# Choosing each expert's tokens from four shorter lists and merging them in pairs

**Profile.** The page is one execution under the profiler, slowest core; times in us unless marked ns, Lnnn a source line. Parts: engine busy times, 40 slices in busy tenths (PEclk is TensorE's granted clock), DMA queues, the critical chain, the costliest instruction groups (busy, mean ns, idle before and its releaser), DMA issues. The chain is left out here.

```text
span 3080.7 us, 33698 instructions
## 1 busy us (share of the span) xinstructions
PE 2841.2 (92%) x13072; PEld 2310.5 (75%) x13072; DVE 1684.3 (55%) x1861; ACT 1352.7 (44%) x1324; POOL 225.1 (7%) x258
## 2 busy tenths in 40 slices
PE   6998989898899399999999999999999999999992
PEld 5777777787677377777877877877778778778771
DVE  4455555543233755655655566556556555665562
ACT  5233333322243245454554555554545545545442
POOL 2010101010100110000000000000000000000001
PEclk9999999999999599999999999999999999999996
DMA  4000000004732456565665665665656656656645
GB/s 133 14 18 28 18 28 18 28 31 144 242 127 89 154 201 218 219 237 197 232 221 208 238 222 207 226 223 218 231 206 231 223 206 238 225 204 228 211 164 181
DMA packets 66293, 515.08 MB, mean 167 GB/s; under 512 B 7952, under 2 KB 8592, under 8 KB 41648
## 3 DMA queue, kind: packets, MB, share of 16 engines
q1 hardware_dynamic: 47952, 449.41, 40.0%
q0 software_dynamic: 18272, 64.74, 7.2%
HBM read 473.57 MB, written 40.89 MB: 167 GB/s over the span
## 5 line engine op out<-in xcount | busy, mean ns | idle before, releaser
L1325 DVE TENSOR_TENSOR big_lo<-ew_raw,big_hi 128x4096 fp32r<-128x4096 f32 x191 | 845.1, 4425 | 483.3 <-ACT big_hi L1265 483.3
L1265 ACT CAST big_hi<-ew_raw 128x4096 fp32r<-128x4096 f32 x192 | 697.5, 3633 | 104.2 <-PE p_bank L1443 91.5
L1439 PE MATMUL s_bank<-big_hi,x_parts 128*128 128x512 f32 x1024 | 404.8, 395 | 1.4 <-DVE x_parts L1334 1.4
L1443 PE MATMUL p_bank<-big_lo,x_parts 128*128 128x512 f32 x1024 | 399.3, 390 | 0.0
L1441 PE MATMUL s_bank<-big_lo,x_parts 128*128 128x512 f32 x1024 | 399.3, 390 | 0.0
L1440 PE MATMUL s_bank<-big_hi,x_parts 128*128 128x512 f32 x1024 | 399.2, 390 | 0.0
L1442 PE MATMUL p_bank<-big_hi,x_parts 128*128 128x512 f32 x1024 | 398.8, 389 | 0.0
L45 PE MATMUL bank<-big_hi,w_hi 128*128 128x512 f32 x576 | 240.7, 418 | 6.6 <-DMA lb<-in_lb_params 6.3
L47 PE MATMUL bank<-big_hi,w_lo 128*128 128x512 f32 x576 | 229.8, 399 | 0.0
L46 PE MATMUL bank<-big_lo,w_hi 128*128 128x512 f32 x576 | 229.8, 399 | 0.0
L1439 PEld LDWEIGHTS s_bank<-big_hi,x_parts 128*128 128x128 f32 x1024 | 192.5, 188 | 43.0 <-issue 1.6
(11 more groups left out here) (217 smaller groups left out, 3928.1 us busy)
## 6 DMA issues: line engine op xcount, KB each, us to landing
ew_raw<-in_expert_weights SPq DMA_DIRECT2D x192, 2048.0 KB, 7.7
w_raw<-in_w_heads SPq DMA_DIRECT2D x48, 256.0 KB, 2.9
tab<-in_tables POOLq DMA_DIRECT2D x20, 512.0 KB, 5.7
x_in<-in_x SPq DMA_DIRECT2D x12, 512.0 KB, 4.1
raw_d<-mixer_y SPq DMA_DIRECT2D x24, 256.0 KB, 3.4
x_d<-in_x POOLq DMA_DIRECT2D x12, 512.0 KB, 4.8
residual<-x_d POOLq DMA_DIRECT2D x12, 512.0 KB, 2.9
ffn_in<-h_d POOLq DMA_DIRECT2D x12, 512.0 KB, 2.9
```

What stands on the lines that cost most here:

```text
L1265: nc.scalar.copy(w_hi[:, c % RING], raw[:, c % RAW]).then_inc(hi_done, 1)
L1325: nc.vector.tensor_tensor(w_lo[:, c % RING], raw[:, c % RAW], w_hi[:, c % RING].bitcast(F32), ALU.subtract).then_inc(lo_done, 1)
L1439: nc.tensor.matmul(s_bank[i][:], operand[:, t, S_HI], hi, start=a, stop=False)
L1443: last = nc.tensor.matmul(p_bank[i][:], operand[:, t, P_BOTH], lo, start=False, stop=b)
```

**Old kernel.**

- median of 3 runs: 3081.16 us (3079.77 to 3086.99)
- span of the profiled execution: 3080.7 us
- busy: TensorE, VectorE, ScalarE, GpSimd: 2841.2, 1684.3, 1352.7, 225.1 us
- output phase: about 819 to 1045 us
- choosing in the experts phase: 1045 to 1074 us
- TensorE's mean granted clock, whole span: 0.959

**Task.**

```python
def expert_choice_ffn(h, w_router, w_gate, w_up, w_down):
    n_tok = bsz * seq
    cap = 2 * n_tok // N_EXPERTS            # 128 sample tokens, 64 prompt tokens
    affinity = jax.nn.softmax((xt @ w_router).astype(jnp.float32), axis=-1)
    g, idx = lax.top_k(affinity.T, cap)     # per expert
    xe = xt[idx]
    he = jax.nn.silu(xe @ w_gate) * (xe @ w_up)
    ye = (he @ w_down) * g[..., None]
    out = zeros.at[idx].add(ye)
```

**Change tried.** The sample's affinities form two lists of 512 tokens (experts at rows 0 and 32), the prompt's two of 256 (rows 64 and 96). A list is transposed and copied into `table` once its tiles are through: at tile 4, tile 8, tile 10 and after the last tile. Rounds are placed by `PAUSES` (after the residual's add, after the normalisation, after the softmax). Each list gives its full count of best tokens, and `merge_lists` combines two sorted lists by comparing the first with the second reversed. The experts phase keeps the fourth list's eight rounds and the prompt's merge.

```diff
-EARLY_ROUNDS = (2, 1, 1, 1, 1, 1, 1, 1, 1)
+LISTS = ((0, 4, 0), (4, 4, 32), (8, 2, 64), (10, 2, 96))
+LIST_ROWS = 96 + NE
+PAUSES = ((0, 0, 0),) * 4 + ((1, 1, 2),) * 4 + ((2, 2, 2),) * 2 + ((2, 2, 1), (3, 4, 0))
...
+def merge_lists(then, nc, best, where, first, second, count, rows, merged, spare):
+    top, at = merged
+    later_top, later_at, is_first = (x[rows, 0:count] for x in spare)
+    then(nc.vector.tensor_copy(top[rows, 0:count], best[list_rows(first), 0:count]))
+    then(nc.vector.tensor_copy(at[rows, 0:count], where[list_rows(first), 0:count]))
+    then(nc.vector.tensor_copy(later_top, best[list_rows(second), count - 1::-1]))
+    then(nc.vector.tensor_scalar(later_at, where[list_rows(second), count - 1::-1], float(LISTS[first][1] * P), None, ALU.add))
+    then(nc.vector.tensor_tensor(is_first, top[rows, 0:count], later_top, ALU.is_ge))
+    then(nc.vector.tensor_tensor(top[rows, 0:count], top[rows, 0:count], later_top, ALU.max))
+    then(nc.vector.tensor_tensor(at[rows, 0:count], at[rows, 0:count], later_at, ALU.subtract))
+    then(nc.vector.tensor_tensor(at[rows, 0:count], at[rows, 0:count], is_first, ALU.mult))
+    return nc.vector.tensor_tensor(at[rows, 0:count], at[rows, 0:count], later_at, ALU.add)
...
+        turned_after = {first + tiles: i for i, (first, tiles, _) in enumerate(LISTS) if first + tiles < TT}
...
+                def list_ready(i):
+                    dve.wait_ge(aff_turned, i + 1)
+                    nc.vector.tensor_copy(table[list_rows(i), list_cols(i)],
+                                          rt[list_rows(i), 0:LISTS[i][1]].rearrange("e k t -> e (k t)")).then_inc(aff_copied, 1)
+                    dve.wait_ge(aff_copied, i + 1)
+                    to_do.extend((i, slot) for slot in range(S_SLOTS if i < 2 else P_SLOTS))
+                def rounds(count):
+                    for i, slot in to_do[:count]:
+                        take_best(then, nc, table, best, where, i, slot)
+                        if i == 1 and slot == S_SLOTS - 1:
+                            then(merge_lists(then, nc, best, where, 0, 1, CAP_S, slice(0, NE), merged, spare))
+                    del to_do[:count]
...
                         nc.vector.tensor_tensor(x[:, t % 2, cols], x[:, t % 2, cols], ob[(2 * t + f) % 4][:], ALU.add)\
                             .then_inc(added, 1)
-                    if t > S_TILES:
-                        sample_rounds(3 * (t - S_TILES) - 2)
+                    if t in turned_after:
+                        list_ready(turned_after[t])
+                    rounds(PAUSES[t][0])
                     dve.wait_ge(rooted, t + 1)
...
-                    if t > S_TILES:
-                        sample_rounds(3 * (t - S_TILES) - 1)
+                    rounds(PAUSES[t][1])
                     dve.wait_ge(routed, t + 1)
...
+                    rounds(PAUSES[t][2])
+                list_ready(len(LISTS) - 1)
...
+                def turn_affinities(i):
+                    first, tiles, row = LISTS[i]
+                    pe.wait_ge(soft, first + tiles)
+                    if i >= 1:
+                        pe.wait_ge(aff_copied, i)
+                    for k in range(tiles):
+                        last = nc.tensor.transpose(rt[0:row + NE, k], affinity[:, k, 0:row + NE], ident[:])
+                    last.then_inc(aff_turned, 1)
...
                     if t + 1 < TT:
                         product(t + 1)
+                    if t in turned_after:
+                        turn_affinities(turned_after[t])
                     pe.wait_ge(h_ready, t + 1)
...
-                for i in range(EARLY, S_SLOTS):
-                    take_best(choose, nc, table, best, where, slice(0, ROWS), slice(0, SEQS[1][1]), i)
-                for i in range(S_SLOTS - P_SLOTS, EARLY):
-                    take_best(choose, nc, table, best, where, slice(PROMPT_ROW, ROWS), slice(0, SEQS[0][1]), i)
-                nc.vector.tensor_copy(where_f, where[:]).then_inc(chosen, 1)
+                for slot in range(P_SLOTS):
+                    take_best(choose, nc, table, best, where, len(LISTS) - 1, slot)
+                merge_lists(choose, nc, best, where, 2, 3, CAP_P, slice(PROMPT_ROW, ROWS),
+                            (table[0:ROWS, BLK + CAP_S - CAP_P:BLK + CAP_S], table[0:ROWS, BLK + 2 * CAP_S - CAP_P:BLK + 2 * CAP_S]),
+                            (hp, silu_p, low)).then_inc(chosen, 1)
```

More of the change, by code:

```diff
@@ L36, with list_of, list_rows, list_cols @@
 ROWS, PROMPT_ROW = 48, 32
-EARLY_ROUNDS = (2, 1, 1, 1, 1, 1, 1, 1, 1)
+S_SLOTS, P_SLOTS = CAP_S // 8, CAP_P // 8
+LISTS = ((0, 4, 0), (4, 4, 32), (8, 2, 64), (10, 2, 96))
+LIST_ROWS = 96 + NE
+PAUSES = ((0, 0, 0),) * 4 + ((1, 1, 2),) * 4 + ((2, 2, 2),) * 2 + ((2, 2, 1), (3, 4, 0))
 CHUNKS = 12
+def list_of(t):
+    return next(i for i, (first, tiles, _) in enumerate(LISTS) if first <= t < first + tiles)
+def list_rows(i):
+    return slice(LISTS[i][2], LISTS[i][2] + NE)
+def list_cols(i):
+    return slice(0, LISTS[i][1] * P)
 def three_products(nc, out, w_hi, w_lo, x_hi, x_lo, start, stop):
@@ L897, in _, with take_best @@
                             n += 1
-def take_best(then, nc, table, best, where, rows, cols, slot):
-    at, t = slice(8 * slot, 8 * slot + 8), table[rows, cols]
+def take_best(then, nc, table, best, where, i, slot):
+    rows = list_rows(i)
+    at, t = slice(8 * slot, 8 * slot + 8), table[rows, list_cols(i)]
     then(nc.vector.max(best[rows, at], t))
@@ L917, in output_phase @@
         table, best, where, token_of, gate_of = routing
-        affinity = sb("affinity", [P, KT, ROWS])
+        affinity = sb("affinity", [P, CH, LIST_ROWS])
+        spare = [sb(f"merge_spare{i}", [ROWS, CAP_S]) for i in range(3)]
+        merged = table[0:ROWS, BLK:BLK + CAP_S], table[0:ROWS, BLK + CAP_S:BLK + 2 * CAP_S]
         ORDER = list(range(CH, TT)) + list(range(CH))
@@ L934, in output_phase @@
         lg = pb("lg", [P, NE])
-        rt = pb("rt", [ROWS, 4, P])
+        rt = pb("rt", [LIST_ROWS, CH, P])
         SS, RMS, RSTD, NMAX, SUM, RSUM = range(6)
@@ L1031, in then @@
                     dve.wait_ge(step, own)
-                def sample_rounds(pause):
-                    for i in range(sum(EARLY_ROUNDS[:pause]), sum(EARLY_ROUNDS[:pause + 1])):
-                        take_best(then, nc, table, best, where, slice(0, NE), slice(0, SEQS[1][1]), i)
+                to_do = []
+                def list_ready(i):
[10 more added lines that the diff above has]
+                    del to_do[:count]
                 def split(numbers):
@@ L1074, in _ @@
                     dve.wait_ge(sum_inv, t + 1)
[L1076 to L1089, removed]
+                    first, _, row = LISTS[list_of(t)]
+                    nc.vector.tensor_scalar(affinity[:, t - first, row:row + NE], ex[:], stat[:, RSUM, t:t + 1], None, ALU.mult).then_inc(soft, 1)
+                    rounds(PAUSES[t][2])
+                list_ready(len(LISTS) - 1)
             @block.tensor
@@ L1133, in _ @@
                     last.then_inc(routed, 1)
[L1134 to L1139, removed]
+                turn_affinities(len(LISTS) - 1)
 def experts_phase(nc, weights, identity, h_dram, acc, routing, big_hi, big_lo):
@@ L1172, in experts_phase @@
         hs, hp = sb("hs", [CAP_S, BLK]), sb("hp", [CAP_P, BLK])
-        where_f = hs[0:ROWS, 0:CAP_S]
+        chosen_gate, chosen_token = table[0:ROWS, BLK:BLK + CAP_S], table[0:ROWS, BLK + CAP_S:BLK + 2 * CAP_S]
+        p_slots = slice(CAP_S - CAP_P, CAP_S)
         ys, yp = table, sb("yp", [CAP_P, D])
@@ L1199, in experts_phase @@
         pool_passed = sem("pool_passed")
-        EARLY = sum(EARLY_ROUNDS)
-        S_SLOTS, P_SLOTS = CAP_S // 8, CAP_P // 8
         S_HI, P_BOTH, S_LO = slice(0, P), slice(P, 2 * P), slice(2 * P, 3 * P)
@@ L1448, in _ @@
                 pe.wait_ge(chosen, 1)
-                for i, rows in enumerate((best, where_f)):
+                for i, rows in enumerate((chosen_gate, chosen_token)):
                     nc.tensor.transpose(s_bank[0][:, i * ROWS:(i + 1) * ROWS], rows[:, 0:CAP_S], ident[0:ROWS, 0:ROWS])\
@@ L1553, in encoder @@
             heads_phase(nc, weights, lb_params, out_norm, identity, masks, big_hi, big_lo, y_dram[GROUPS:], u_dram)
-        routing = (sb("table", [P, D]), sb("best", [ROWS, CAP_S]), sb("where", [ROWS, CAP_S], U32),
+        routing = (sb("table", [P, D]), sb("best", [LIST_ROWS, CAP_S]), sb("where", [LIST_ROWS, CAP_S], U32),
                    sb("token_of", [P, NE, 2], U32), sb("gate_of", [P, NE, 2]))
```

**After the run.** Slower: a run takes 0.54% more time than it did.

The changed kernel takes 3098.6 us (median of 4 runs, 3097.96 to 3100.22) against 3082.0 us of the kernel before (median of 4, 3079.77 to 3086.99): slower by 16.6 us. The ratio is 1.0054, 95% interval [1.0040, 1.0068].

A forecast was written before the change was run, and what follows sets the result against it. Where the change acts, VectorE and TensorE were taken to hand one chain back and forth. 3081 + 16.5 (stalls and crowding) + 3.5 (clock) - 8 (tail) = 3093 us; predicted 3092, range 3082 to 3100.

The forecast's parts named there:

- The stalls in three tiles: Output phase, tiles 4, 8 and 10: TensorE stalls about 5.6, 8 and 7.5 us behind the list's transposes, copy, rounds and normalisation.
- What the kernel before lost there: Output phase, tiles 9 and 10 of the old kernel: about 9.5 us of stalls, set against 26 us, leaving 16.5 lost.
- The 1 us each for tiles 5 to 7 and for the last tile: Output phase: crowding adds 1 us in tiles 5 to 7 together and 1 us in the last tile.
- Crowding in tile 9: Output phase, tile 9: crowding adds about 3 us.
- TensorE's clock: Output phase: idle stretches lower TensorE's granted clock; two more of them add 3.5 us.
- The tail: After the last tile: VectorE saves 14 us, GpSimd's subtraction lets about 9 through, less 1 for a weight load: 8 gained.
- The other side: Whole kernel: clock holds, all 14 us come through, 3083.5 us, no change; within 0.3% was given 0.36.

**Why the prediction was right in direction, and where its sum was off.**

The main cause of the 16.6 us is an order of work that the change introduces: at tiles 4, 8 and 10 VectorE waits for a finished list's transposes before it normalises the tile, and TensorE issues those transposes behind the product of the next tile. With only that order turned round, transposes ahead of the product and VectorE's work untouched, the ratio to the kernel before fell from 1.0054 to 1.0004, 15.4 us, and the stretch of tiles 4 to 11 from 156.05 to 140.85 us (136.56 in the kernel before). A second cost, 10.2 us, took most of what the shorter rounds saved: the first copy of the last merge stood still beside GpSimd's subtraction.

- **The stalls in three tiles.** The prediction held that the transposes, the copy, one or two rounds and the normalisation would follow the product one after the other and stop TensorE for about 5.6, 8 and 7.5 us. The trace has 5.2, 7.5 and 7.0 us between the product's end and the transposes of the tile's rows, of which TensorE was idle 4.56, 6.86 and 6.60 us. The mechanism was right and each size about 0.5 us too high, because the list's transposes took 0.60, 0.60 and 0.38 us and not 1.1.
- **What the kernel before lost there.** The prediction set 9.5 us of stalls in the old tiles 9 and 10 against this. The trace of the kernel before has TensorE idle 1.45 and 3.15 us for VectorE in tile 9 and not at all in tile 10; by length the two tiles are 8.5 us above twice tile 8's 16.20 us. The 1 us each for tiles 5 to 7 and for the last tile measured +2.2 and -1.6 us.
- **Crowding in tile 9 and TensorE's clock.** The prediction put 3 us on tile 9 for VectorE's many rounds and 3.5 us on lower clocks. Tile 9's stall was 0.19 us. The clock cost more: from the first transpose of a tile's rows to the start of its softmax's last operation it was 7.3 us in tiles 4 and 8, after idle times of 4.6 and 6.9 us, against 4.8 in tile 3, 2.6 us each time. In tile 10 transposes and logits took 5.6 us against 3.0, 2.6 us again; in the kernel before only tile 9 was slowed so (4.9 us), beside tile 11, which is slow in both. The net of these is about 5.8 us, an estimate from these rows. That the sum for the output phase still came out near is luck, as the errors offset one another: 20 us were forecast for the output phase, and 18.8 came (19.5 in the tiles, less 0.7 up to the first late round).
- **The tail.** This step failed, in an overlap that it counted on. The prediction let GpSimd's 8.85 us subtraction bound the gather, and so took 9 of VectorE's 14 us as gained, 8 after a meeting with the next weight load. Its sum lets VectorE's merge run beside that subtraction. It doesn't: the merge's first copy began 0.13 us after the subtraction and stood until it ended, 8.73 us for 16x64 elements, so that the merge (1.9 us), the transposes back and the token tables came behind the subtraction and not under it. The gather went out 5.4 us sooner and not 9, and its rows took 1.65 us longer (1 us was forecast), beside the load of another weight chunk of 2 MB that the subtraction's end releases (273 GB/s moved in that wait against 134): 3.8 us net. With the subtraction behind the gather's issue the copy took 0.18 us and the kernel fell by 10.2 us; in the kernel before, which has no merge, the same move changed nothing (ratio 1.0002).
- **The sum.** 20 - 8 = 12 us were forecast; the two traces give 18.8 - 3.8 = 15.0, and the medians 16.6. The missing 4.2 us of the tail and the 1.2 us too many in the output phase make up the 3 us between the first two. The range of 3082 to 3100 us held the 3098.6, near its upper end; the forecast of 3092 us (3093 by its sum) was 6.6 us short.
- **The other side.** The prediction's way to no change was that the clock holds and all 14 us come through in the tail. With the subtraction moved they do: from the first late round to the transposes of the gathered rows it was 21.7 us, against 35.7 in the kernel before. The kernel still took 3086.6 us, since the stalls and the slower clock behind them stayed.

That the change's own saving is real is shown by both moves together: 3071.3 us, ratio 0.9967 [0.9955, 0.9980], while the subtraction's move alone gave the kernel before nothing. What is open is how the last 4.3 us in the output phase (2.5 to 7.1 us, by which executions are compared) divide between VectorE's added rounds and TensorE's waits for the softmax (1.3 to 2.1 us per list); no run took these apart.

**What to carry to other kernels.**

When an engine that runs a tile ahead is given a small extra job on which another engine waits, place the job ahead of the long one and count what the other engine must still do before it hands back; here the wrong side of an 11 us product cost 15 us in three tiles. Before counting a shortened stretch as gained, look at what runs beside it at its new end: both who must finish next, and whether the operations that now come there can run beside it at all. Here a small copy of 8.7 us in the trace was such a meeting, and moving the long operation behind the gather's issue gave back 10.2 us.

**What the runs showed of the hardware.**

A VectorE copy of 16x64 f32 from SBUF to SBUF took 8.73 us while GpSimd subtracted two SBUF tensors (8.83 us, begun 0.13 us earlier), 8.42 us when it began 0.45 us after GpSimd, as in this timeline of the kernel with only TensorE's transposes moved, and 0.18 us with GpSimd idle.

```profile
1055.59 8.82 POOL L1264 TENSOR_TENSOR big_lo<-ew_raw,big_hi 128x4096 fp32r<-128x4096 f32 x1 [20.45 <-ACT big_hi L1300]
...
1056.04 8.42 DVE L927 COPY table<-best 16x64 f32<-16x64 f32 x1
```

VectorE's rounds (max, max_index, match_replace) were not held: in the kernel before, where the subtraction ran from 1057.12 to 1065.97 us, they took 3.88 and 3.90 us beside it, the same as ahead of it. Each row here begins a round.

```profile
1057.01 1.22 DVE L903 MAX8 best<-table 48x8 f32<-48x1024 f32 x1
1060.89 1.22 DVE L903 MAX8 best<-table 48x8 f32<-48x1024 f32 x1
1064.79 1.22 DVE L903 MAX8 best<-table 48x8 f32<-48x1024 f32 x1
```

By the Trainium skill ("SBUF — State Buffer", "Who interferes with whom") VectorE's copies can take a pair of SBUF ports that it shares with GpSimd, whichever engine begins first keeps the pair for its whole instruction, and an instruction of VectorE with one SBUF input outside the two-port modes doesn't need it. The traces agree where GpSimd begins first: 8.73 us for the copy, and 3.88 us for a round, whose rows have one input each. No run here has the copy begin first.

TensorE's granted clock was 0.50 of full speed, 1.2 instead of 2.4 GHz, over the window of tile 11, where it was idle for 10.94 us before its transposes. The eight transposes of a tile's rows took 1.97 us after idle times of 4.56 us and more, and 1.03 us in tile 5, behind a product with no idle time.
